# A macaron hybrid layer in float32: the low part of three weight slots in twelve made by an adding transfer

**Profile.** The page is one execution under the profiler, slowest core; times in us unless marked ns, Lnnn a source line. Parts: engine busy times, 40 slices in busy tenths (PEclk is TensorE's granted clock), DMA queues, the critical chain, the costliest instruction groups (busy, mean ns, idle before and its releaser), DMA issues.

```text
span 2591.4 us, 34224 instructions
## 1 busy us (share of the span) xinstructions
PE 2562.1 (99%) x13659; PEld 2103.4 (81%) x13659; DVE 1954.8 (75%) x2311; ACT 1339.8 (52%) x1568; POOL 189.2 (7%) x346
## 2 busy tenths in 40 slices
PE   8999999999999999999999999999999999999998
PEld 7888888888888777878788888888888888888887
DVE  6888888887767796959666766555668888888876
ACT  5555555555556366446455544433455455555554
POOL 2000000000000011010001112000100000000000
PEclk9999999999999999999999999999999999999999
DMA  6767676667776575656488779643767677766655
GB/s 213 232 210 242 210 236 218 217 208 228 216 210 195 184 228 159 179 165 181 146 280 257 252 245 281 201 155 130 239 190 230 222 226 225 227 219 218 210 201 175
DMA packets 278576, 548.21 MB, mean 212 GB/s; under 512 B 25020, under 2 KB 35424, under 8 KB 278032
## 3 DMA queue, kind: packets, MB, share of 16 engines
q1 hardware_dynamic: 253904, 478.60, 58.3%
q0 software_dynamic: 24192, 66.89, 8.8%
q10 hardware_dynamic: 320, 0.53, 0.1%
HBM read 508.15 MB, written 37.77 MB: 211 GB/s over the span
## 4 chain that ended last, share of the span: by engine, by line
PE 86%; DVE 8%; ACT 3%; DMA 2%; issue 1%; POOL 0%; SPq 0%; DVEq 0%; ACTq 0%; POOLq 0%
PE pp L794 14%; PE pp L795 14%; PE pp L796 14%; PE pp L415 11%; PE pp L416 11%; PE pp L417 11%; DVE wlo L376 2%; PE pa L794 1%; PE pb L796 1%; PE pb L795 1%; PE pb L794 1%; PE pa L795 1%; PE pa L796 1%; ACT whi L371 1%; DMA raw<-in_ffn_w_up 1%
## 5 line engine op out<-in xcount | busy, mean ns | idle before, releaser
L376 DVE TENSOR_TENSOR wlo<-raw,whi 128x1024 fp32r<-128x1024 f32 (+1 forms) x764 | 919.6, 1216 | 345.9 <-ACT whi L371 326.2
L371 ACT ACTIVATE whi<-raw 128x1024 fp32r<-128x1024 f32 (+1 forms) x764 | 798.0, 1053 | 626.5 <-PE pp L417 438.1
L794 PE MATMUL pp<-whi,xhi 128*128 128x512 f32 x1040 | 404.6, 389 | 0.0
L795 PE MATMUL pp<-whi,xlo 128*128 128x512 f32 x1040 | 404.6, 389 | 0.0
L796 PE MATMUL pp<-wlo,xhi 128*128 128x512 f32 x1040 | 404.6, 389 | 0.0
L415 PE MATMUL pp<-whi,xhi 128*128 128x512 f32 (+1 forms) x928 | 370.6, 399 | 0.7 <-DVE xlo L533 0.7
L417 PE MATMUL pp<-wlo,xhi 128*128 128x512 f32 (+1 forms) x928 | 359.6, 388 | 0.1
L416 PE MATMUL pp<-whi,xlo 128*128 128x512 f32 (+1 forms) x928 | 359.6, 387 | 0.0
L847 ACT ACTIVATE whi<-tw 128x1024 fp32r<-128x1024 f32 x124 | 131.6, 1062 | 276.3 <-PE pp L796 131.6
L794 PEld LDWEIGHTS pp<-whi,xhi 128*128 128x128 f32 x1040 | 195.2, 188 | 40.7
L796 PEld LDWEIGHTS pp<-wlo,xhi 128*128 128x128 f32 x1040 | 195.2, 188 | 40.6
(11 more groups left out here) (528 smaller groups left out, 3669.7 us busy)
## 6 DMA issues: line engine op xcount, KB each, us to landing
raw<-in_ffn_w_gate SPq DMA_DIRECT2D x176, 512.0 KB, 4.3
raw<-in_ffn_w_up SPq DMA_DIRECT2D x176, 512.0 KB, 4.7
raw<-in_ffn_w_down SPq DMA_DIRECT2D x176, 512.0 KB, 4.6
raw<-in_w_in SPq DMA_DIRECT2D x144, 512.0 KB, 4.3
hid_dram<-hid_t POOLq DMA_DIRECT2D x43, 512.0 KB, 5.0
xq<-hid_dram POOLq DMA_DIRECT2D x156, 128.0 KB, 3.8
raw<-in_w_lift SPq DMA_DIRECT2D x32, 512.0 KB, 5.9
raw<-in_w_out SPq DMA_DIRECT2D x32, 512.0 KB, 5.1
```

The lines of the kernel that those rows point to most:

```text
L371: nc.scalar.activation(whi[:, s, :, 0:width], raw[:, r % RING, :, 0:width], ACT.Copy).then_inc(whi_ready, 1)
L376: nc.vector.tensor_tensor(wlo[:, s, :, 0:width], raw[:, r % RING, :, 0:width], whi[:, s, :, 0:width].bitcast(F32), ALU.subtract).then_inc( ...
L794: nc.tensor.matmul(out, a_hi, whi[:, s, block, :], start=start, stop=False)
L795: nc.tensor.matmul(out, a_lo, whi[:, s, block, :], start=False, stop=False)
```

**Old kernel.**

- measured, median of 3 (range): 2603.64 us (2597.94 to 2605.32)
- span of the profiled execution: 2591.4 us
- PE busy: 2562.1 us (99%)
- PE weight loads busy: 2103.4 us (81%)
- DVE busy: 1954.8 us (75%)
- ACT busy: 1339.8 us (52%)
- POOL busy: 189.2 us (7%)
- DMA, mean: 212 GB/s
- granted TensorE clock: full in every slice
- chain that ended last: PE 86%, DVE 8%, ACT 3%, DMA 2%, issue 1%

**Computes.**

```python
# T = 256 tokens, D = 2048, D_FF = 5632, float32, depth 1
h = h + 0.5 * swiglu(rmsnorm(h), w_gate, w_up, w_down)       # first feed-forward
u = rmsnorm(h); proj = u @ w_in                              # RWKV-7 and gated DeltaNet branches, gates
h = h + merged @ w_out
h = h + cross_attention(rmsnorm(h), rmsnorm(mem))
h = h + 0.5 * swiglu(rmsnorm(h), w_gate2, w_up2, w_down2)    # second feed-forward
y = rmsnorm(h)
# swiglu(x) = (silu(x @ w_gate) * (x @ w_up)) @ w_down, with w_gate and w_up of 2048 x 5632
```

**Modification.** In each of the twenty chunks, slots t = 2, 6 and 10 no longer get their low part from VectorE. ScalarE writes `whi` as before, and then a second copy of `raw`, scaled by -1 and rounded in the same way, into `wlo`. GpSimd waits for that and issues a transfer that adds the `raw` slot onto `wlo`, within on-chip memory. TensorE waits for the landing of this transfer in place of VectorE's subtraction, and so does the next load into the same `raw` slot. One semaphore that was used for two loads is shared to free a name for the new one.

```diff
+GU_MOVED = (2, 6, 10)
...
         def raw_free(sp, r):
             if r >= RING:
-                sp.wait_ge(wlo_ready, freed_by[r - RING] + 1)
+                last = freed_by[r - RING]
+                if last in lo_moved:
+                    wait_moved(sp, last)
+                else:
+                    sp.wait_ge(wlo_ready, last + 1)
+
+        def wait_moved(eng, w):
+            eng.wait_ge(sem("lo_moved"), 16 * lo_moved[w])
...
+        def negate_hi(act, w):
+
+            r = raw_of[w]
+            nc.scalar.activation(wlo[:, w % RING, :, :], raw[:, r % RING, :, :], ACT.Copy, scale=-1.0).then_inc(sem("acts_ready"), 1)
+
+        def move_lo(pool, w, mark):
+
+            r = raw_of[w]
+            pool.wait_ge(sem("acts_ready"), ACTS[mark])
+            nc.gpsimd.dma_start(wlo[:, w % RING, :, :].bitcast(F32), raw[:, r % RING, :, :],
+                                accum_op=ALU.add).then_inc(sem("lo_moved"), 16)
...
         def hidden_turns(pool, tag):
             pool.wait_ge(sem("sums_ready"), SUMS[tag, "x"])
-            for i in range(NFC):
-                hidden_out(pool, tag, i)
+            for i in SEVEN:
+                plain = prods[tag + "gu"][2 * i]["pair"]["plain"]
+                move_lo(pool, plain[GU_MOVED[0]][2], (tag, "gu", i, "negated", GU_MOVED[0]))
+                hidden_out(pool, tag, i - 1)
+                for t in GU_MOVED[1:]:
+                    move_lo(pool, plain[t][2], (tag, "gu", i, "negated", t))
+            hidden_out(pool, tag, NFC - 1)
...
-            pe.wait_ge(wlo_ready, n + 1)
+            if n in lo_moved:
+                wait_moved(pe, n)
+            else:
+                pe.wait_ge(wlo_ready, n + 1)
...
                     split_hi(act, w, 0)
+                    if w in lo_moved:
+                        negate_hi(act, w)
...
-                    split_lo(dve, w, 0)
+                    if w not in lo_moved:
+                        split_lo(dve, w, 0)
```

More of the change, by code:

```diff
@@ L136, in plan @@
     state = dict(p=0, slot=0, raw=0, t=0, s=0, n=0, d=0, freed=[0, 0])
-    raw_of, freed_by = {}, {}
+    raw_of, freed_by, lo_moved = {}, {}, {}
     last = [None, None]
@@ L153, in unit_slots, with pair_slots @@
         return w, r
-    def pair_slots(a, b, units, after):
+    def pair_slots(a, b, units, after, by_dma=()):
         js = [j for j in range(a["ns"]) if j not in units]
@@ L160, in pair_slots @@
             pair["plain"].append((pr, j, *plain_slot()))
+            if t in by_dma:
+                w = pair["plain"][-1][2]
+                lo_moved[w] = len(lo_moved) + 1
             if t < len(js):
@@ L204, in ffn @@
         turned(tag + "act", NFC, by_pe=0)
-        products(tag + "gu", 2 * NFC, [KT], ups=nats[tag + "act"], seven=lambda i: (GU_UNITS, GU_AFTER) if i in SEVEN else None)
+        products(tag + "gu", 2 * NFC, [KT], ups=nats[tag + "act"], seven=lambda i: (GU_UNITS, GU_AFTER, GU_MOVED) if i in SEVEN else None)
         products(tag + "dn", NDC, [FT], seven=lambda q: (DN_UNITS[tag][q], DN_AFTER[tag][q]))
@@ L226, in plan @@
     ffn("f2")
-    return prods, turns, nats, moved, raw_of, freed_by
+    return prods, turns, nats, moved, raw_of, freed_by, lo_moved
 def count_marks():
@@ L239, in count_marks @@
                 sums += [(tag, "gu", i, u, step) for step in (1, 2, 3)]
-            acts += [(tag, "gu", i, "copied"), (tag, "gu", i, "gate")]
+            na = KT // SK - len(GU_UNITS)
+            acts += [(tag, "gu", i, "negated", t) for t in GU_MOVED if t <= na]
+            acts.append((tag, "gu", i, "copied"))
+            acts += [(tag, "gu", i, "negated", t) for t in GU_MOVED if na < t <= na + 4]
+            acts.append((tag, "gu", i, "gate"))
+            acts += [(tag, "gu", i, "negated", t) for t in GU_MOVED if t > na + 4]
             banks.append((tag, "gu", i))
@@ L256, in build @@
 def build(nc, A):
-    prods, turns, nats, moved, raw_of, freed_by = plan()
+    prods, turns, nats, moved, raw_of, freed_by, lo_moved = plan()
     SUMS, ACTS, BANKS = count_marks()
@@ L346, in raw_free, with lo_count @@
             if r >= RING:
-                sp.wait_ge(wlo_ready, freed_by[r - RING] + 1)
+                last = freed_by[r - RING]
[5 more added lines that the diff above has]
+            eng.wait_ge(sem("lo_moved"), 16 * lo_moved[w])
+        def lo_count(w):
+            return 2 if w - 1 in lo_moved else 1
+        def negate_hi(act, w):
[6 more added lines that the diff above has]
+                                accum_op=ALU.add).then_inc(sem("lo_moved"), 16)
         def slot_of(base_slot, j):
@@ L376, in split_lo @@
             nc.vector.tensor_tensor(wlo[:, s, :, 0:width], raw[:, r % RING, :, 0:width],
-                                    whi[:, s, :, 0:width].bitcast(F32), ALU.subtract).then_inc(wlo_ready, 1)
+                                    whi[:, s, :, 0:width].bitcast(F32), ALU.subtract).then_inc(wlo_ready, lo_count(n))
         def multiply(pe, pr, free, acts, width=CW, k0=0, ahead_of=()):
@@ L2284, in lift_act @@
                     if c == 2 and j == 0:
-                        act.wait_ge(sem("mem_loaded"), 16 * TT)
+                        act.wait_ge(sem("gain_mem_loaded"), 16 * TT + 16)
                     if c == 2 and j in (0, 2):
@@ L2627, in gain_turn @@
         def gain_turn(pe):
-            pe.wait_ge(sem("gain_loaded"), 16)
+            pe.wait_ge(sem("gain_mem_loaded"), 16)
             nc.tensor.transpose(pb[:, 2, 0:KT], gs[0:KT, 0, 0:P], ident[0:KT, 0:KT]).then_inc(prm_turned, 1)
@@ L2833, in _ @@
                     for tt in range(TT):
-                        sp.dma_start(msb[:, tt, :], A["mem"][0, tt * P:(tt + 1) * P, :]).then_inc(sem("mem_loaded"), 16)
+                        sp.dma_start(msb[:, tt, :], A["mem"][0, tt * P:(tt + 1) * P, :]).then_inc(sem("gain_mem_loaded"), 16)
             for phase, ws in (("out", ("w_out",)), ("mkv", ("w_mk", "w_mv")), ("mq", ("w_mq",)), ("mo", ("w_mo",))):
@@ L2848, in _ @@
         def _(act):
-            act.dma_start(gs[0:KT, 0, 0:P], A["ffn1_norm"][0].rearrange("(m p) -> m p", p=P)).then_inc(sem("gain_loaded"), 16)
+            act.dma_start(gs[0:KT, 0, 0:P], A["ffn1_norm"][0].rearrange("(m p) -> m p", p=P)).then_inc(sem("gain_mem_loaded"), 16)
             nc.scalar.preload_act_table(ACT.Silu)
```

**Effect.** Slower: a run takes 9.5% more time than it did.

| | before | after |
|---|---|---|
| measured, median of four | 2601.51 us (2597.94 to 2605.32) | 2844.87 us (2843.84 to 2848.92) |
| span of the profiled execution | 2591.4 us | 2843.6 us |
| mean granted TensorE clock | full in every slice | 0.963 |

The ratio is 1.0947, with an interval of 1.0922 to 1.0973: 243.4 us slower. (The kernel before has one more execution here than in the table ahead.)

What follows compares the result with a forecast made beforehand. TensorE was taken to bound the gate/up chunks. Delays of 5.0, 5.0 and 2 us made about 12 us a chunk, 240 over twenty chunks; the forecast was 2845 us, between 2765 and 2970.

Steps and rivals of the forecast that it cites:

- TensorE bounds the stage, so work taken off VectorE brings nothing: Gate/up chunks: TensorE busy 40.00 of 40 us, VectorE with 5 to 6 us to spare; three fewer subtractions a chunk gain nothing.
- The low part of a slot behind a unit comes late by two copies and a transfer: Slots t = 2 and t = 6: copies end about 211.1 us, transfer lands about 217.2, TensorE wants the slot at 212.18.
- The transfer takes 6 us, so each such slot is 5.0 us late: Slots t = 2 and t = 6: adding transfer of 512 KB assumed at 6 us, making each slot 5.0 us late.
- two bounds, 5.0 and 7.5 us: Adding transfer: 5.0 us as for a plain 512 KB one, 7.5 us by the slope from 128 KB to 512 KB.
- Slot t = 10 costs another 2 us, as its raw slot is loaded late: Slot t = 10 in each chunk: its raw slot, t = 6's, is free only at that landing; 2 us lost.
- the 13 us of the step: Slot t = 10: load 4.8, two copies 2.1, transfer 6, with hand-overs about 13 us, against TensorE's 10.9 for four plain slots.
- The loss is the sum of the waits: Gate/up chunks: 5.0 us each at t = 2 and t = 6, 2 at t = 10; about 12 a chunk, 240 over twenty.

**Why the prediction was right in its total and wrong in three of its terms.**

The main cause: two of the three moved slots in each chunk stand right behind a unit, whose four slots take TensorE so little time that a reused slot is wanted 3.4 us after it is free. Two ScalarE copies (2.0 us), a hand-over ahead of them and one behind (0.3 each) and the adding transfer (4.6) now stand there in a row, 7.2 us. TensorE, which before was busy for 40.00 of 40 us, waits forty times, 154.7 us in all, and behind each wait it runs 8 to 15 products at half clock; its busy time is 94.0 us higher. With only those two slots moved the kernel was 242.3 us slower, with all three 243.4.

- *TensorE bounds the stage, so work taken off VectorE brings nothing.* Right. VectorE's busy time fell by 66 us and not a microsecond of it shows in the time.
- *The low part of a slot behind a unit comes late by two copies and a transfer.* Right in its mechanism: with the negated copy written first, one copy of 1.0 us less in the row, the kernel was 40.6 us faster, and TensorE waited 31.2 us less, 0.8 us in each of the forty waits.
- *The transfer takes 6 us, so each such slot is 5.0 us late.* Mis-sized. It landed after 4.6 us, and the waits were 4.06 us at t = 6 and mostly 4.2 to 4.7 at t = 2 by the weight loads (171.7 us over forty), 3.9 us by the products. The step took 6 us between two bounds, 5.0 and 7.5 us, both drawn from transfers of the kernel before, which ran beside a stream of loads. In the changed kernel the loads pause, since the ring of raw slots is full or waits for the transfer itself, and it has the DMA engines nearly alone: from its start at the t = 6 looked at, and at a t = 2, where it took 5.0 us, after some 2 us. Where the loads kept coming longer, with only t = 10 moved or with t = 1, 5 and 10, the same transfer took 7.3 and 7.1 us at the median.
- *Slot t = 10 costs another 2 us, as its raw slot is loaded late.* Wrong. TensorE never waited for it, and putting t = 10 back on VectorE changed the loss by 1.1 us. The row was there, but shorter than the 13 us of the step: in one chunk the transfer of t = 10 landed 11.6 us after that of t = 6 (259.58 to 271.16 us), as it took 4.5 us and not 6. TensorE, for its part, took 12.4 us over the four slots ahead in place of 10.9, as eight products were at half clock. With the clock held up by products in the gaps, waits of 0.1 to 1.6 us did appear at t = 10 in some chunks. By itself, with no other slot moved, t = 10 cost 47.0 us.
- *The loss is the sum of the waits.* This left out a term. The sum counted 40 x 5.0 + 20 x 2 = 240 us of waiting, and the waiting was 154.7. TensorE's busy time, which the sum left as it was, rose by another 94.0 us. Most of that is products at 1.2 GHz behind each gap: with the gaps filled by products whose result nobody reads, the clock stayed at full and the extra busy time, the filling taken off, fell from 94.0 to 9.5 us.

So 2845 us for a measured 2844.87 is two errors that cancelled: about 85 us too much waiting, and 94 us of busy time, 84.5 of it slow products, that the sum did not have. The direction of the change and the waits behind the units were read rightly; the exact number is luck.

**What to carry to other kernels.**

Before work is moved from an engine with slack onto a transfer, count the time between the buffer's release and its next use at the very place, not on average: one ring of four gave 3.4 us behind a unit and 8.2 us elsewhere, and the same sixty transfers, three a chunk, cost 243 us at t = 2, 6 and 10 and 134 us at t = 1, 5 and 10. On a TensorE that is never idle, charge each gap of some 4 us with the slow products behind it as well, here 2.1 us on top (84.5 us over forty). And take a transfer's time from a kernel with the traffic that will run beside it: the same 512 KB took 4.6 us with the loads at rest and 7.1 to 7.4 us among them.

**What the runs showed of the hardware that was not expected.**

- A wait of 4.06 us was enough for the granted clock to fall from 1.00 to 0.50; it came back within 4 us of steady products, which started 0.43 us apart instead of 0.227. The length of a wait alone does not tell whether the clock falls. With only t = 10 moved, eight slow products follow a wait of 2.22 us, and none a wait of 3.19 us; what else decides it stays open. The stretches behind these two waits (columns: span, PE, PEld, DVE, ACT, POOL, then the granted clock, DMA share and GB/s), and the weight loads at their ends:

```profile
415.00:420.00 5.00, 4.88 (x21) 4.05 (x22) 1.59 (x2) 1.02 (x1) 0.00 (x0) 1.00 0.75 254
460.00:465.00 5.00, 4.97 (x15) 3.93 (x16) 1.50 (x2) 1.25 (x2) 0.00 (x0) 0.66 0.76 267
...
415.12 0.19 PEld L830 LDWEIGHTS pp<-whi,xhi 128*128 128x128 f32 x1 [3.19 <-DMA wlo<-raw]
...
460.02 0.19 PEld L830 LDWEIGHTS pp<-whi,xhi 128*128 128x128 f32 x1 [2.22 <-DMA wlo<-raw]
...
461.36 0.33 PEld L830 LDWEIGHTS pp<-whi,xhi 128*128 128x128 f32 x1
```

  The forty waits of the changed kernel, 3.97 to 5.33 us, were all followed by half clock. (The Trainium skill, "TensorE: Matmul & The Clock Gate", section "Why this matters for your kernels", warns of idle gaps of TensorE between bursts of products as the clock falls behind them; the 94.0 us of extra busy time here agree, and so do the 9.5 us with the gaps filled.)
- An adding transfer of 512 KB from one on-chip buffer onto another took 4.5 to 5.5 us over the sixty, with the DMA engines to itself for all or most of that time. That is about what a load of 512 KB from DRAM took in the same kernel, 4.6 to 4.8 us at the median for the feed-forward weights, but beside other loads. (The Trainium skill, "DMA: Bandwidth & Descriptors", section "Issuing engines are not separate DMA queues", says that transfers from all engines interleave on the same sixteen DMA engines; the 7.4 us that it took among the loads, with only t = 10 moved, fit that.)
